# Half-width level products and longer runs of gate matmuls in a hybrid encoder step

### What does this kernel compute?

```python
def hgrn2_chunk(state, q, k, v, log_f):
    b = jnp.cumsum(log_f, axis=1)
    causal = jnp.tril(jnp.ones((c, c), dtype=bool))[None, :, :, None, None]
    decay = jnp.exp(jnp.where(causal, b[:, :, None] - b[:, None, :], -jnp.inf))
    scores = jnp.einsum('btshd,bshd->bhts', q[:, :, None] * decay, k)
    o = jnp.einsum('bhts,bshv->bthv', scores, v) + jnp.einsum('bthd,bhdv->bthv', q * jnp.exp(b), state)
    b_end = b[:, -1]
    new_state = jnp.exp(b_end)[..., None] * state + jnp.einsum(
        'bshd,bshv->bhdv', k * jnp.exp(b_end[:, None] - b), v)
    return new_state, o

g_a, g_b, g_c = jnp.split(jax.nn.sigmoid(gates), N_BRANCHES, axis=-1)
merged = g_a * (y_a @ lp['w_out_a']) + g_b * (y_b @ lp['w_out_b']) + g_c * (y_c @ lp['w_out_c'])
```

### Which lines change?

At levels 2 to 32 (to 16 in the short tile) one unit of six heads replaces two of three: the weights stay (all keys of the tile), the moving side is the later half of each block of queries alone, and one masked copy of 384 columns replaces two. The copy waits on the copy of the level before of its own tile. The gate matmuls are issued twelve behind every odd tick and not six behind each; `done_before`, by which evictions, stores and splits go, follows that. In attention the five gate matmuls of a step all come behind the product over the values; before, two of them came ahead of it.

```diff
@@ in block_recurrence
                 if pos < len(levels(i)):
-                    lv += 1 if pos == len(levels(i)) - 1 else 2
+                    lv += 1 if pos else 2
                     lv_of[i, pos] = lv
...
         def done_before(tick):
-            return fl.done(LEAD_IN + PER_TICK * tick)
+            return fl.done(LEAD_IN + 2 * PER_TICK * (tick // 2))
...
@@ recur_level
                     return
+                if s > 1:
+                    level_unit(range(B_HEADS), lambda bank, j, h: pe.matmul(
+                        blocks(bank[0:t, j * t // 2:(j + 1) * t // 2], s), k[:, h, :],
+                        blocks(q[:, h, :], 2 * s)[:, :, s:], start=True, stop=True))
+                    return
                 for hs in halves:
                     level_unit(hs, lambda bank, j, h: pe.matmul(
                         bank[0:t, j * P:j * P + t], k[:, h, :], q[:, h, :], start=True, stop=True))
...
-                fl.fill(pe, PER_TICK)
+                if tick % 2:
+                    fl.fill(pe, 2 * PER_TICK)
...
@@ keep_level
+                if pos:
+                    dve.wait_ge(lv_free, lv_of[i, pos - 1])
                 if 2 * s == t:
-                    n = lv[0]
                     bank = level_bank()[0:s, 0:B_HEADS * s].rearrange("p (h t) -> p h t", h=B_HEADS)
-                    dve.wait_ge(lv_free, n)
                     V.tensor_copy(smat[0:s, i % 2, :, s:t], bank).then_inc(lv_free, 1)
+                    return
+                if s > 1:
+                    bank = level_bank()[0:t, 0:B_HEADS * t // 2].rearrange("p (h b u) -> p h b u", h=B_HEADS, u=s)
+                    held = smat[0:t, i % 2, :, 0:t].rearrange("p h (b u) -> p h b u", u=2 * s)[:, :, :, s:]
+                    m = blocks(masks[0:t, LEVELS.index(s), 0:t], 2 * s)[:, :, s:]
+                    m = m.unsqueeze(1).to_broadcast([t, B_HEADS, t // (2 * s), s])
+                    V.copy_predicated(held, m, bank).then_inc(lv_free, 1)
                     return
...
-LEAD_IN_A, PER_TURN, PER_SLOT = 24, 3, (2, 3)
+LEAD_IN_A, PER_TURN, PER_SLOT = 24, 3, (0, 5)
```

### What does the profiler show before the change?

One profiled execution on the slowest core, in us unless ns is written; L12 is line 12 of the kernel. 1 busy time (PEld: TensorE's weight loads), 2 busy tenths in 40 slices (PEclk: granted clock), 3 DMA queues, 4 the chain that ended last, 5 costly groups with the idle time before them and its releaser, 6 DMA issues. The chain is left out here.

```text
span 2430.1 us, 37175 instructions
## 1 busy us (share of the span) xinstructions
PE 2325.2 (96%) x14722; PEld 2194.7 (90%) x14722; DVE 1209.0 (50%) x2110; ACT 703.6 (29%) x1428; POOL 642.8 (26%) x725
## 2 busy tenths in 40 slices
PE   6989999999999999979999998989999999999997
PEld 5989999999999999868879898979899899898896
DVE  4115599999990677345543455154233233232335
ACT  5223421212212132344444323243122122121222
POOL 2443541212321777400001221242121212121213
PEclk8999999999999999999999999999999999999999
DMA  4342132323223643432216533231111111111104
GB/s 157 110 110 79 51 95 78 102 81 98 85 98 123 179 115 108 122 108 78 70 39 192 167 113 101 79 122 53 52 35 51 36 50 39 47 48 39 52 17 155
DMA packets 208951, 214.64 MB, mean 88 GB/s; under 512 B 32624, under 2 KB 190064, under 8 KB 208816
## 3 DMA queue, kind: packets, MB, share of 16 engines
q1 hardware_dynamic: 208816, 212.80, 28.1%
HBM read 153.34 MB, written 59.43 MB: 88 GB/s over the span
## 5 line engine op out<-in xcount | busy, mean ns | idle before, releaser
L250 POOL TENSOR_TENSOR w_lo<-w_raw,w_hi 128x2048 fp32r<-128x2048 f32 (+2 forms) x41 | 174.6, 4259 | 638.0 <-ACT w_hi L243 638.0
L2400 POOL TENSOR_TENSOR w_lo<-w_raw,w_hi 128x2048 fp32r<-128x2048 f32 x31 | 142.9, 4608 | 589.2 <-ACT w_hi L2424 589.2
L263 PE MATMUL ps<-f_hi,w_hi 128*128 128x384 f32 (+1 forms) x768 | 251.1, 327 | 2.4 <-POOL ff_u_lo L2396 2.4
L263 PE MATMUL ps<-f_hi,w_lo 128*128 128x384 f32 (+1 forms) x768 | 251.2, 327 | 0.0
L263 PE MATMUL ps<-f_lo,w_hi 128*128 128x384 f32 (+1 forms) x768 | 250.8, 327 | 0.0
L263 PE MATMUL ps<-h_hi,w_lo 128*128 128x384 f32 (+1 forms) x768 | 250.5, 326 | 0.0
L263 PE MATMUL ps<-h_lo,w_hi 128*128 128x384 f32 (+1 forms) x768 | 250.3, 326 | 0.0
L263 PE MATMUL ps<-h_hi,w_hi 128*128 128x384 f32 (+1 forms) x768 | 250.3, 326 | 0.0
L599 ACT ACTIVATE b_stage<-ps 128x256 f32<-128x256 f32 (+4 forms) x203 | 84.8, 418 | 534.3 <-PE ps L263 534.3
L2477 DVE TENSOR_TENSOR big<-big,ps 128x512 f32<-128x512 f32 x144 | 98.9, 687 | 272.0 <-PE ps L263 272.0
L263 PE MATMUL ps<-w_hi,h_hi 128*128 128x256 f32 (+1 forms) x792 | 225.7, 285 | 8.2 <-PEq L295 4.3
(11 more groups left out here) (226 smaller groups left out, 5467.0 us busy)
## 6 DMA issues: line engine op xcount, KB each, us to landing
w_raw<-in_w_in SPq DMA_DIRECT2D x34, 1024.0 KB, 5.7
w_raw<-in_w_up SPq DMA_DIRECT2D x16, 1024.0 KB, 5.3
w_raw<-in_w_down SPq DMA_DIRECT2D x16, 1024.0 KB, 5.1
gm_gate<-d_gate SPq DMA_DIRECT2D x48, 192.0 KB, 2.5
d_gate<-gatef_stage SPq DMA_DIRECT2D x28, 192.0 KB, 3.5
gm_y_raw<-d_y SPq DMA_DIRECT2D x8, 576.0 KB, 5.4
n_x<-in_x_prompt SPq DMA_DIRECT2D x8, 512.0 KB, 5.1
w_raw<-in_w_mem_kv SPq DMA_DIRECT2D x4, 1024.0 KB, 6.1
```

What stands on the lines that cost most here:

```text
L250: engine.tensor_tensor(g.w_lo[:, s, 0:size], g.w_raw[:, s, 0:size], g.w_hi[:, s, 0:size].bitcast(F32), ALU.subtract).then_inc(g.w_split, 1)
L263: last = pe.matmul(out, left(a, kk), right(b, kk), start=(kk == 0 and n == 0), stop=(kk == k - 1 and n == 2))
L2400: G.tensor_tensor(g.w_lo[:, slot, :], g.w_raw[:, slot, :], g.w_hi[:, slot, :].bitcast(F32), ALU.subtract).then_inc(g.w_split, 1)
```

### What were the times without the change?

| what | us |
|---|---|
| time, median of 3 runs (2433.97 to 2435.49) | 2435.18 |
| profiled execution, its own time | 2431.93 |
| its span | 2430.1 |
| TensorE busy (share of the span) | 2325.2 (96%) |
| VectorE busy | 1209.0 (50%) |
| ScalarE busy | 703.6 (29%) |
| GpSimd busy | 642.8 (26%) |
| masked copy of a level at L1412, median of one of two | 0.582 |
| distance between starts of gate matmuls of 384 columns in a run | 0.17 |

### What was expected?

TensorE was taken to bound the recurrence, busy 40.00 of 40.00 us. Savings of 10.6, 3.4 and 4.4 us less two allowances of 3 us gave 12.4 us, so 2423 us; range 2409 to 2434 us.

### Did it help?

The edit hardly moved the run time (+0.37%).

The changed kernel takes 2445.55 us (median of 7 executions, 2442.65 to 2449.82), against 2435.18 before: a ratio of 1.0037, with a 95% interval of 1.0025 to 1.0049. It is slower by about 9 us by that ratio (the medians are 10.4 us apart), where 12 us less were forecast.

What follows compares the result with a forecast made beforehand.

Steps and rivals of the forecast that it cites:

- The level products: Recurrence: 44 units of twelve passes stream half the columns, each pass 0.02 us shorter, saving 10.6 us.
- The switches: Between fp32 work and gate matmuls, some 0.075 us each: recurrence loses 45 (3.4 us), attention one in 58 steps (4.4 us).
- New waits: Recurrence: GpSimd's unchanged work in less time, 3 us lost; attention: most steps without slack, another 3 us lost.
- the strongest way to a slower kernel: Recurrence: GpSimd becomes the pace, TensorE waits 0.5 us in 45 pairs of steps, 22 us, near 2439 us; slower 0.09.
- the missing slack: Attention, between the turned probabilities' copy and the product over the values: 0.36 us of two gate matmuls leaves; 3 us lost.

### Why was the prediction wrong?

The prediction was 2423 us, on the wrong side: 12.4 us less were forecast, and the kernel takes 9 to 10 us more (2445.55 against 2435.18, a ratio of 1.0037).

**Main cause.** The slowdown is the attention part of the change, the two gate matmuls that no longer stand ahead of the product over the values. That part alone on the kernel before took 2444.04 us (1.0031 times before); the change with that part undone took 2436.94 us (1.0005 times, no difference). Most of it lies in the last 30 us of attention: from the last memory scores to the first merge product 37.6 us instead of 30.7. There TensorE's granted clock drops from full speed to half for 13.6 us, and TensorE waits three times for ScalarE's copy. With the new order in the last ten steps alone the same stretch took 32.2 us at full clock: the waits cost about 1.5 us and the clock about 5.4. The 48 steps before lose another 1.5 us in the two traces of before and after.

**The level products (forecast to save 10.6 us): the step that failed first.** The forecast took the price of a pass with 128 weight columns and 64 moving columns from six transposes of the short tile, 0.085 us each by their own starts. The passes of the change take 0.107 us, against 0.105 us with 128 moving columns: nothing is saved, and half-width products alone took 1.0005 times the time before. Beside each other in one trace, a unit of twelve passes with 64 moving columns takes 0.84 us with 64 weight columns and 1.39 us with 128. The six transposes were misread: the gaps at both ends (0.27 and 0.29 us to the neighbouring gate matmuls, which start 0.17 us apart in a run) belong to them, and with them a pass takes 0.12 us. The trace of the kernel before had the comparison: six transposes with 128 moving columns, and then the gate matmuls around the six with 64 (the one ahead, and the second behind):

```profile
902.55 0.34 PE L947 MATMUL ps<-h_hi,w_lo 128*128 128x384 f32 x1
902.72 0.81 PE L1227 MATMUL ps<-ident,hr_key 128*128 128x128 f32 x6
...
903.56 0.34 PE L947 MATMUL ps<-h_lo,w_hi 128*128 128x384 f32 x1
...
1015.90 0.34 PE L947 MATMUL ps<-h_hi,w_lo 128*128 128x384 f32 x1
...
1016.97 0.34 PE L947 MATMUL ps<-h_lo,w_hi 128*128 128x384 f32 x1
```

From the gate matmul ahead to the second behind it is 1.01 us with 128 columns and 1.07 us with 64: nothing is saved there either. The Trainium skill's page "TensorE: Matmul & The Clock Gate", section "LDWEIGHTS (loading the stationary operand)", says that a load's time goes with the columns of the weights, P / 1.2 ns. By that page 128 columns are an estimate of 107 ns, and the pace of the passes agrees (0.107 us), though the rows of the loads themselves last 0.19 us; for 64 columns it would be 53 ns, and the trace shows 70 from pass to pass.

**The switches (forecast to save 3.4 us in the recurrence, 4.4 in attention).** In the recurrence, 12 and 6 fp32 passes side by side between two gate matmuls took 2.30 us from the one to the second behind, 1.95 us without the gate matmuls themselves; apart they took some 2.0 us. A switch is worth about 0.05 us, 2 us for all 45: not visible beside an interval of 0.1%. In attention the 48 steps with full tiles became 1.5 us longer, not shorter. Sixteen steps in the middle of attention, with 16 switches fewer and the same 80 gate matmuls, took 77.99 us before (from 1128.44 to 1206.43) and 77.99 us after (from 1131.07 to 1209.06): a switch less saved nothing there, and why is open.

**New waits (forecast to cost 3 us in the recurrence and 3 in attention).** GpSimd did not become the pace, which the forecast held for the strongest way to a slower kernel: the change without its attention part lost nothing. In attention, the missing slack was seen rightly, and its direct price was small: three waits of 0.47 us at the end, where there are no scores to cover ScalarE's copy. With only the last ten steps in the new order that stretch became 1.5 us longer. What the sum had no term for was the clock.

**How the clock comes into it, and what stays open.** My first explanation, that the waits let the clock fall, was refuted: with two gate matmuls ahead again in the last four steps the waits were gone, the clock stood at half for some 20 us, and the kernel took 2447.33 us. With the six steps of the short tile put back as well, the clock stayed up in the trace and the time went to 2439.58 us. In those six steps the new order lets TensorE run 4.4 us (1274.63 to 1279.02 us) without a gate matmul, on fp32 passes mostly of 64 moving columns; at the same place the kernel before has 2.4 us (1274.42 to 1276.85). In all three traces with the new order both in those six steps and in the 48 before, the clock fell; in the other five, those before and with attention put back among them, it did not. But the new order of the short tile isn't sufficient: with the last ten steps alone changed the kernel took 2438.48 us (1.0010 times before), and the clock stayed up in its trace, which is of the shortest of its twelve executions; three of the twelve took over 2444 us, at a lower mean clock, and weren't traced. What the 48 steps before add to the cause stays open: it may be their own work or only the moment at which the thin stretch begins; no run shifted the stretch in time with its content kept.

The same page of the Trainium skill, section "What's actually happening", says that a block in hardware sets the clock by how busy TensorE has been. The trace agrees only if busy isn't read as the profile's busy share: in the run without the waits that share was 10.00 of 10 us while the clock stood at half, and 9.61 of 10 us just before, as in kernels whose clock stayed up.

### What carries over to other kernels?

Before halving a matmul's moving side, look in the trace for passes with the same weight width: here a pass of 128 weight columns takes 0.105 to 0.107 us with 128 or with 64 moving columns, while one of 64 weight columns took 0.070. Filler matmuls may do more than fill waits: here the clock stayed up with two of five back in their old places in the last ten steps, and fell with them moved. When they are moved, check the granted clock window by window at the thinnest tile, since a stretch at half clock can cost more than the waits beside it (5.4 against 1.5 us). And price a group of passes from the neighbour ahead to the neighbour behind, not by its own starts.

### What was not expected of the hardware?

With two gate matmuls ahead of the product again in the last four steps, the clock fell to its lower level while TensorE was busy nearly throughout by the profile: with no wait over 0.38 us in the steps before, it went from 1.00 (1270 to 1280 us) to 0.50 (1280 to 1300 us). With the same order in the last ten steps it fell in the traced execution of one kernel (2444.04 us) and not in that of another (2438.48 us), which differ only in the 48 steps before.
